# Experts: products of the last pair moved ahead of the second last pair's down products

## The diff under test

The load order and the schedule of the last two pairs are changed. Before, it was gate, up, down of pair 14, then gate, up, down of pair 15. Afterwards it is gate and up of pair 14, gate and up of pair 15, down of pair 14, down of pair 15. The combine of pair 14 moves from between the halves of the last up product to behind the down products of pair 14. The turned activations of pair 15 get a buffer of their own (`HTlast`), since those of pair 14 are still needed; their copy waits for the earlier user of that memory and no more for the down products of the pair before.

```diff
+    names = {"g": "w_gate_experts", "u": "w_up_experts", "d": "w_down_experts"}
+    for kind, i in pair_order():
         for h in range(2):
             for q in range(2):
+                w = I[names[kind]][0, 2 * i + q]
...
+def pair_order():
+    order = [(kind, i) for i in range(NP) for kind in "gud"]
+    order.remove(("d", NP - 2))
+    order.insert(-1, ("d", NP - 2))
+    return order
...
     def product(kind, i):
         b = banks.take()
         for h in range(2):
-            if kind == "u" and i == NP - 1:
-                combine(i - 1, (2 * h, 2 * h + 1))
             S.append(("gu", kind, i, h, b))
...
         one("turn_h", i)
         if i:
             next_group(i, g, more, one)
-        down(i)
+        if i == NP - 1:
+            down(i - 1)
+            combine(i - 1)
+        if i != NP - 2:
+            down(i)
...
-        SG, HF, HT = (at(n, 124 + 2 * i, [128, 4, 128]) for i, n in enumerate(("SG", "HF", "HT")))
+        SG, HF, HT0 = (at(n, 124 + 2 * i, [128, 4, 128]) for i, n in enumerate(("SG", "HF", "HT")))
+        HT = [HT0] * (NP - 1) + [at("HTlast", 96, [128, 4, 128])]
...
-                u = first_moe + 12 * i + {"g": 0, "u": 4, "d": 8}[kind] + 2 * h
+                u = first_moe + 4 * pair_order().index((kind, i)) + 2 * h
...
-                if i:
+                if i == NP - 1:
+                    act.wait_ge(m.v, ("SW", NP - GP - 1))
+                elif i:
                     act.wait_ge(m.p, ("d", i - 1, 1))
-                e.copy(HT[:, :, :].rearrange("p j f -> p (j f)"), PS[:, b, :]).then_inc(*m.a(("HT", i)))
+                e.copy(HT[i][:, :, :].rearrange("p j f -> p (j f)"), PS[:, b, :]).then_inc(*m.a(("HT", i)))
```

More of the change, by code:

```diff
@@ L171, in make_plan_moe @@
     plan = []
[L172 to L177, removed]
+    names = {"g": "w_gate_experts", "u": "w_up_experts", "d": "w_down_experts"}
+    for kind, i in pair_order():
         for h in range(2):
             for q in range(2):
-                w = I["w_down_experts"][0, 2 * i + q].rearrange("(p k) n -> p k n", k=4)
-                plan.append(Unit(("d", i, h), w[:, 2 * h:2 * h + 2, :], 2, D))
-    return plan
+                w = I[names[kind]][0, 2 * i + q]
+                if kind == "d":
+                    plan.append(Unit((kind, i, h), w.rearrange("(p k) n -> p k n", k=4)[:, 2 * h:2 * h + 2, :], 2, D))
+                else:
+                    plan.append(Unit((kind, i, h), w.rearrange("(p k) n -> p k n", k=8)[:, 4 * h:4 * h + 4, :], 4, FF))
+    return plan
+def pair_order():
[3 more added lines that the diff above has]
+    return order
 FCUTS = [(0, 512), (512, 1024), (1024, 1408)]
@@ L1268, in down @@
                             for q in range(2):
-                                x = e.matmul(PS[64 * q:64 * q + 64, b + c, :], HT[:, j, 64 * q:64 * q + 64],
+                                x = e.matmul(PS[64 * q:64 * q + 64, b + c, :], HT[i][:, j, 64 * q:64 * q + 64],
                                              w[q][:, jj * D + c * 512:jj * D + c * 512 + 512], start=j == 0, stop=j == 3)
```

## What the kernel has to compute

```python
    def expert_block(args):
        xb, e = args
        h = jax.nn.silu(xb @ w_gate[e]) * (xb @ w_up[e])
        return h @ w_down[e]

    y_blocks = lax.map(expert_block, (x_blocks, blk_e))
    y_rows = y_blocks.reshape(P, D) * row_w[:, None].astype(y_blocks.dtype)
    return jax.ops.segment_sum(y_rows, row_tok, num_segments=T + 1)[:T]
...
        moe = hierarchical_moe(hn, w_router_group[l], b_router_group[l], w_router_expert[l],
                               b_router_expert[l], w_gate_experts[l], w_up_experts[l], w_down_experts[l])
        x = x + moe.reshape(B, S, D).astype(x.dtype)
```

## Baseline

| | before |
|---|---|
| median of 3 runs | 1856.3 us (1854.83 to 1857.27) |
| span of the profiled execution | 1852.7 us |
| PE busy | 1777.7 us (96%) |
| DVE busy | 797.6 us (43%) |
| ACT busy | 559.9 us (30%) |
| HBM read | 322.94 MB, mean 178 GB/s over the span |
| L1246 (gate and up) busy | 140.1 + 88.9 us, x416 and x400 in the two largest groups |

### One profiled run, no edit

One profiled execution on the slowest core, in us unless ns is written; L12 is line 12 of the kernel. 1 busy time (PEld: TensorE's weight loads), 2 busy tenths in 40 slices (PEclk: granted clock), 3 DMA queues, 4 the chain that ended last, 5 costly groups with the idle time before them and its releaser, 6 DMA issues.

```text
span 1852.7 us, 19967 instructions
## 1 busy us (share of the span) xinstructions
PE 1777.7 (96%) x8436; PEld 1293.0 (70%) x8436; DVE 797.6 (43%) x1183; ACT 559.9 (30%) x864; POOL 12.5 (1%) x22
## 2 busy tenths in 40 slices
PE   7999998998999999989899999999989999999998
PEld 6777887874444444434488888887867788888886
DVE  4667874643233332323543233325477433323324
ACT  4556435441111111100332212223345422212222
POOL 0000000000000000000000000000000000000000
PEclk9999999998999999999999999999999999999999
DMA  5222225445899999999822322232310322332231
GB/s 194 92 69 69 91 81 173 182 161 219 364 421 421 421 421 421 421 419 422 340 64 74 125 92 94 87 102 92 114 59 22 111 88 74 103 114 86 82 107 46
DMA packets 93167, 330.59 MB, mean 178 GB/s; under 512 B 6176, under 2 KB 15536, under 8 KB 68368
## 3 DMA queue, kind: packets, MB, share of 16 engines
q1 hardware_dynamic: 88784, 317.81, 45.5%
q0 software_dynamic: 1984, 7.25, 1.1%
q10 hardware_dynamic: 2304, 4.20, 0.6%
HBM read 322.94 MB, written 6.29 MB: 178 GB/s over the span
## 4 chain that ended last, share of the span: by engine, by line
PE 85%; DMA 5%; DVE 5%; ACT 4%; issue 1%; SPq 0%; DVEq 0%; ACTq 0%
PE PS L1346 10%; PE PS L1347 10%; PE PS L1348 10%; PE PS L1246 10%; PE PS L1342 9%; PE PS L1343 8%; PE PS L1344 8%; PE PS L1269 5%; PE PS L1217 2%; PE PS L1218 2%; PE PS L1419 2%; DMA rawz<-in_w_up_experts 2%; PE PS L1279 1%; PE PS L1280 1%; DMA rawx<-in_w_gate_experts 1%; DMA rawx<-in_w_up_experts 1%
## 5 line engine op out<-in xcount | busy, mean ns | idle before, releaser
L2018 DVE TENSOR_TENSOR lo<-raw,hi 128x2048 fp32r<-128x2048 f32 (+2 forms) x130 | 235.7, 1814 | 458.7 <-ACT hi L1638 458.6
L1638 ACT CAST hi<-raw 128x2048 fp32r<-128x2048 f32 (+2 forms) x132 | 201.2, 1529 | 372.2 <-PE PS L1344 231.1
L1346 PE MATMUL PS<-xh_ffn,hi 128*128 128x512 f32 x576 | 225.0, 391 | 0.9 <-DVE sg_ffn L2157 0.9
L1348 PE MATMUL PS<-xh_ffn,lo 128*128 128x512 f32 x576 | 224.2, 389 | 0.0
L1347 PE MATMUL PS<-xl_ffn,hi 128*128 128x512 f32 x576 | 224.1, 389 | 0.0
L1246 PE MATMUL PS<-raw,XG 128*64 128x512 f32 x416 | 140.1, 602 | 5.8 <-DVE YL L1995 2.7
L1342 PE MATMUL PS<-hi,th_ffn 128*128 128x512 f32 x352 | 137.1, 390 | 0.0
L1344 PE MATMUL PS<-hi,tl_ffn 128*128 128x512 f32 x352 | 137.0, 389 | 0.0
L1343 PE MATMUL PS<-lo,th_ffn 128*128 128x512 f32 x352 | 136.9, 389 | 0.0
L1346 PEld LDWEIGHTS PS<-xh_ffn,hi 128*128 128x128 f32 x576 | 108.1, 188 | 23.4 <-issue 1.3
L1348 PEld LDWEIGHTS PS<-xh_ffn,lo 128*128 128x128 f32 x576 | 108.1, 188 | 22.6
(11 more groups left out here) (417 smaller groups left out, 3051.7 us busy)
## 6 DMA issues: line engine op xcount, KB each, us to landing
raw<-in_w_in SPq DMA_DIRECT2D x26, 1024.0 KB, 5.1
raw<-in_w_gate_experts SPq DMA_DIRECT2D x26, 1024.0 KB, 15.4
raw<-in_w_up_experts SPq DMA_DIRECT2D x26, 1024.0 KB, 14.7
rawz<-in_w_up_experts SPq DMA_DIRECT2D x26, 1024.0 KB, 12.4
rawz<-in_w_down_experts SPq DMA_DIRECT2D x26, 1024.0 KB, 13.9
raw<-in_w_down_experts SPq DMA_DIRECT2D x24, 1024.0 KB, 13.3
rawz<-in_w_gate_experts SPq DMA_DIRECT2D x24, 1024.0 KB, 16.0
raw<-in_ffn_w_gate SPq DMA_DIRECT2D x16, 1024.0 KB, 5.2
```

What stands on the lines that cost most here:

```text
L1346: e.matmul(o, h[:, kk, c], xh[:, k, :], start=s0, stop=False)
L1348: x = e.matmul(o, l[:, kk, c], xh[:, k, :], start=False, stop=s1)
L1638: e.copy(q.hi[:, a:b], q.raw[:, a:b]).then_inc(*a_hi((u, 0) if part == 0 else u))
L2018: e.tensor_tensor(q.lo[:, a:b], q.raw[:, a:b], q.hi[:, a:b].bitcast(F32), ALU.subtract).then_inc(*v_lo(key))
```

## Expected

The prediction took the weights' transfers (421 GB/s) to set the pace in both orders. By its landings and waits the last down product ends 1.7 us later and shifts everything behind: 1857.8 us, range 1854.8 to 1861.0.

## On the chip

| | before | changed |
|---|---|---|
| median | 1856.05 us (4 runs, 1854.83 to 1857.27) | 1864.57 us (4 runs, 1862.31 to 1865.74) |
| span of the profiled execution | 1852.7 us | 1862.5 us |
| PE busy | 1777.7 us (96%) | 1779.2 us (96%) |
| DVE, ACT busy | 797.6, 559.9 us | 797.7, 559.8 us |
| HBM read | 322.94 MB, mean 178 GB/s | 322.94 MB, mean 177 GB/s |

A forecast was written before the change was run, and what follows sets the result against it.

The forecast's parts named there:

- What bounds the stage: Last pairs' expert stage: weights' transfers set the pace at 421 GB/s, last down weights landing near 903 us in both orders.
- What the new order does up to the last down product: Last two pairs on TensorE: the last down product ends near 909.4 us, 1.7 us later than 907.7.
- The idle time for YL: Behind the second last pair's down products, ahead of its combine: TensorE idles about 2.1 us exposed, for YH and YL.
- TensorE's idle time for HF: Behind the last pair's up product: HF's 1.1 us stays exposed, since the turn still stands right behind that product.
- Everything behind is shifted by it: All work after the last down product: moves later by the same 1.7 us.
- The prediction's way to a slower kernel: Second last pair's combine, last down: new idle stretches lower the clock, doubling some 4 us; slower by over 0.2%: 0.12.

## Looking back

### Why the prediction was wrong

**The measured outcome and its cause.** The change made the kernel 8.5 us slower (ratio 1.0046, 1.0034 to 1.0057). The main cause is a PSUM bank, one of the eight places that TensorE's results go to in rotation. Moving the down products and the combine (the product that puts the experts' results back to the tokens' rows, in four row blocks) shifted the rotation of banks by two, so that the combine of the last pair's fourth row block, and no longer the third's, stands in bank 0, where the next layer's first product goes. That product's wait for an addition to `x_sb` (the tokens' rows; VectorE adds each combine to them and so frees its bank) grew from 3.0 to 8.5 us. The kernel before with only this shift of banks took 1861.53 us beside 1854.87 us (1.0041, 1.0026 to 1.0055); the changed kernel with only the old start bank took 1857.96 us (1.0015, 1.0005 to 1.0025).

**What bounds the stage: right.** The prediction had the weights' transfers set the pace in both orders. They moved 419 GB/s from 880 to 900 us after the change, against 421 before, and the second last pair's last down weights, landed at 894.21 us, are on the chain that sets the end.

**What the new order does up to the last down product: right, and well sized.** The forecast was an end 1.7 us later. Counted from the copy of the second last pair's turned activations, the end came 2.0 us later (38.16 against 36.12 us); 1.2 us more lies between the two profiles ahead of that copy, where both kernels do the same work. The terms: waits of 1.4 us for the turned activations (HT) and 0.4 us for weights went; waits of 1.3 and 0.8 us for weights and one of 1.7 us for the scaled and split results of the second last pair (YL) came; 3.8 less 1.8 is 2.0 us. The idle time for YL had been put at 2.1 us and was 1.7. TensorE's idle time for HF, the last pair's gate times up, had been put at 1.1 us and was 0.6, as in the kernel before. The 1.7 us on the 1856.3 us of before give 1858.0 us, where the forecast said 1857.8; that is no matter here. With the old start bank put back and the last pair's turns moved into the idle time for YL, nothing was gained (38.1 us for the same stretch, 38.0 without the move): the turns had stood in a wait for weights.

**"Everything behind is shifted by it": this step failed.** It took for granted that the work behind the last down product keeps its shape. The order of every engine's work there is the same as before, and so is the data it needs; what moved is which bank each combine writes, and so which addition must be done before the next layer may write bank 0. From the last down product to the first feed-forward matmul it took 16.9 us in place of 11.3: 5.6 us for which the sum had no term. The old profile held a warning, though a small one: its first feed-forward matmul waited 3.0 us, and the wait ended with an addition to `x_sb` that made no data for it. Most of that was a wait for data as well, since the product's own operand (`xl_ffn`) was whole only 0.6 us ahead of the end of that addition; the bank alone cost 0.6 to 1.2 us. After the change the operand was whole 6.1 us ahead of it. A row that names such an addition means that a buffer ends the wait, and which buffer a step gets is a thing that this change moves.

**The clock: the mechanism was named, but for another place.** The prediction's way to a slower kernel (about 1862 us) was that new idle stretches would halve the clock for the combine of the second last pair and the last down products. Both ran at full clock. That 1862 us lies nearer to the measured time than the forecast does is luck. The clock fell behind the experts: TensorE had no matmul from 919.2 to 927.8 us, the granted clock was 0.50 (1.2 GHz, of 2.4) from 924 to 926 us and still from 930 to 932, and nine matmuls took 0.43 us in place of 0.23, the ones at either end of them 0.77 and 0.40. From its first matmul to silu the feed-forward product took 8.0 us in place of 5.8. The Trainium skill, page "TensorE: Matmul & The Clock Gate", section "Wait — 56ns, not 53.3ns?", gives 426.7 and 215.7 ns from start to start for 512 columns at the two levels; these traces agree at 0.43 us and stand a little above the second at 0.23.

**The sum.** By the profiled executions it is 2.0 (order) + 5.6 (bank) + 2.2 (clock), 9.8 us, beside 8.5 us between the medians. With the old start bank 3.1 us are left between the medians, and its trace has 1.9 us for the order and 1.6 us for the clock. Why half speed meets the feed-forward matmuls there, behind a gap as long as that of the kernel before, stays open: no run held the clock apart from the idle time, and each kernel has one profile, so it is not shown that the clock falls at the same place in every execution.

The Trainium skill, page "Perfetto Trace Analysis", section "Matmuls", advises to rotate independent matmul groups through the PSUM banks, so that the evacuation of one overlaps the next. The kernel did so before and after, and the runs show that where the rotation stands counts as well: 6.7 us for a shift by two banks.

### What to carry to other kernels

When steps that take buffers in rotation are moved, work out which buffer every later step gets, past the end of the stage, and whose release that buffer waits for; or fix the rotation's start at a stage's border, so that an edit cannot shift it. Ask of each wait at a border whether the releaser makes data that the waiting step reads, or only frees its place, and when the data itself was ready: the profile names only what came last. Moving short work into an idle stretch gains only if that work stood on the path where it was.

### What was not expected of the hardware

With gaps of 11.3 and 11.4 us between the last down product and the feed-forward product, the clock's low phase came at different places. Windows of the kernel before:

```profile
912.00:914.00 2.00, 2.00 (x6) 1.61 (x5) 1.70 (x5) 0.42 (x3) 0.00 (x0) 0.50 0.21 80
...
920.00:922.00 2.00, 2.00 (x10) 1.66 (x9) 1.78 (x3) 0.07 (x1) 0.00 (x0) 1.00 1.02 347
```

And of the changed kernel with the old start bank:

```profile
914.00:916.00 2.00, 2.00 (x10) 1.66 (x9) 1.80 (x4) 1.80 (x5) 0.00 (x0) 1.00 0.09 33
...
924.00:926.00 2.00, 2.00 (x6) 1.59 (x5) 1.62 (x4) 0.31 (x2) 0.00 (x0) 0.50 0.74 285
```

In the kernel before, the low clock met the combine of the last pair and was over ahead of the feed-forward product, which began at 918.97 us and reached silu in 5.8 us. In the other, the combine ran at full clock and the feed-forward matmuls from 922.71 us on at half, and the same stretch took 7.4 us. So a gap of the same length cost 1.6 us more, by where the low phase fell.

The kernel before with the shifted bank had both low phases, one in the combine and one behind the gap of 17.0 us:

```profile
914.00:916.00 2.00, 2.00 (x6) 1.63 (x5) 1.55 (x5) 0.61 (x3) 0.00 (x0) 0.50 0.22 84
...
924.00:926.00 2.00, 0.00 (x0) 0.00 (x0) 1.58 (x5) 1.49 (x2) 0.00 (x0) 0.50 0.85 302
```

In these profiles, one for each kernel, the low phase in the combine comes with the old order (two of two) and is missing in the new one (three of three). In all of them but the unchanged kernel a low phase meets the feed-forward product. What decides it was not tested.
